# Eighteen input chunks of a state-space mixer computed as nine pairs of seven half-width products, with the residual parked in DRAM meanwhile

## The chip, the cores and the metric

The kernel runs on one core of one Trainium2 chip, in float32 throughout. The metric is the device time of one execution in microseconds (us). Three executions of the kernel before took 2984.93, 2986.44 and 2988.70 us; the median, 2986.44 us, is what the change is measured against.

## The reference, cut to what matters

Two blocks are chained on 512 tokens of width 1024. The first is a mixer (a gated convolution beside a state-space branch) followed by a mixture of 64 experts, the second is two attention layers. The change touches the mixer of the first block only:

```python
n1 = _rmsnorm(h, norm1_g[i]) * (1.0 + sc1) + sh1          # h is the residual
glu_in, z, xbc, dt_raw, gate_in = jnp.split(n1 @ w_in, cuts, axis=-1)
xbc = jax.nn.silu(_causal_dwconv(xbc, ssm_conv_w, ssm_conv_b))   # 4 taps
xs, bm, cm = jnp.split(xbc, [D_INNER, D_INNER + 512], axis=-1)
x = xs * dt                                               # in _ssd, per head
h = h + g1 * _mixer(n1, ...)
```

`xbc` has 3072 columns. The kernel computes it in 24 chunks of 128 columns: chunks 0 to 15 are `xs`, the last eight are `bm` and `cm`.

## The kernel before, in words

Activations are stored transposed: 128 partitions hold a slice of the width, the free axis holds the 512 tokens. `nT` is the normed input (8 slices of 128x512), `xT` the residual, `ring` three slots of 2 MB through which SyncE (SP) streams all weights in a fixed list `slabs` (built at L244 to L305). Each entry names the semaphore and the count at which the slot it occupies may be overwritten; the loop at L2060 issues the loads in that order and waits, in order, for the slot three entries back. Of the slabs in this stage six hold four input chunks each, and four in between hold columns of `w_ada`, which VectorE (DVE) multiplies by hand (`ada_product`, L2830) to get the modulation vector.

Every engine has its own program, written out by hand, and runs it strictly in order; `wait_ge` stops an engine until a semaphore has reached a count. For the input chunks the programs are:

- TensorE (PE), the loop at L2327. For chunk c it multiplies 8 weight blocks of 128x128 with the 8 slices of `nT` into one PSUM bank, 5 + c % 3. Ahead of chunk 4 it computes the cumulative sums of the decay (results in banks 1 to 4). After chunk c it transposes chunk c - 5 (`xs_turn`, L2316), into bank 0 or 1 in turn; after chunks 9, 13, 17 and 21 it sums four columns of a finished modulation product (`later_columns`, L2266).
- ScalarE (ACT), the loop at L2611. It copies the chunk from PSUM to `XP` (three buffers), applies silu to the convolved chunk before it, and in between takes sines for position tables and copies the cumulative sums to `LS` and `RR`.
- DVE, the loop at L2849. For chunk c: four convolution taps from `XP` into `CA`, then `xdt(c - 6)`, which multiplies the transposed chunk by dt (L2822), then two steps of `ada_product`.
- GpSimd (POOL) has nothing but three DMA issues in this stage: two position tables, after the sines, and `rr_d` (L2132), the store of `RR`.

A transposition needs the bank that the multiplication two chunks back has read. That wait stands in `xs_turn`:

```python
pe.wait_ge(S("xbc_done"), c + 1)
if c >= 2:
    pe.wait_ge(S("xdt_ready"), c - 1)
```

Other projections of the kernel (the state-space output, the conv branch, the second block) are already computed in pairs by `seven_products` (L1961). Two chunks of 128 columns and a width of 1024 make 2x2 blocks, the tokens are split in halves of 256, and seven half-width products of sums replace eight. POOL makes four sums of weight blocks (`pair_matrix_sums`, L2005), DVE four groups of sums of `nT` once per input (`column_sum`, L838). ACT copies PSUM halves out twice (`pair_first_copy` L2014, after product 1; `pair_second_copy` L2020, after product 5). DVE puts the pair together (`pair_combine`, L2024); its last addition needs all seven products:

```python
dve.wait_ge(S("fp"), 7 * n + 6)
...
dve.wait_ge(S("fp"), 7 * n + 7)
dve.tensor_tensor(v3(PS[:, yb_, :], THALF), v3(PS[:, yb_, :], THALF), pu, ALU.add).then_inc(S("combined"), 1)
```

Later in the mixer three pairs of the conv gate also read `nT`. Their sums of `nT` are made right before them, by eight DVE instructions (`first_sums`, `right_sums`, L3012 to L3015), into `CVT`. DVE then scales the mean (L3018), centres the conv branch (L3020) and goes on; ACT squares each centred slice (`v_square`, L2714) before it turns to the first pair's copies.

## Time and profile before

| | |
|---|---|
| median of three runs | 2986.44 us |
| the profiled execution | 2975.56 us |
| its span, first to last instruction | 2973.5 us |
| TensorE busy | 2680.6 us, 90% of the span |
| VectorE busy | 1822.5 us, 61% |
| ScalarE / GpSimd busy | 628.1 / 635.2 us, 21% each |
| mean granted TensorE clock | 0.968 of full speed |

The profiled execution is one execution on its own: its span is 2.1 us shorter than its time, and its time is 10.9 us under the median. Times inside the trace count from the first instruction. "Busy" adds up the instructions of an engine; an instruction's line number is that of a helper where one helper issues them all (L2233 is every plain matmul, L1971 every half-width product). A float32 matmul shows up as two records, so 8 matmuls are x16. In the trace the input chunks run from 43 to 230 us, the conv gate pairs from 699 to 762 us, and the experts from 0.9 to 1.8 ms.

### The profile page before, as it was taken

Reading aid. Unit: us, or ns where it says so; the run is one execution under the profiler, and the core shown is the slowest. Engines: PE = TensorE matmul, PEld = TensorE weight load, DVE = VectorE, ACT = ScalarE, POOL = GpSimd, SP = SyncE. Lnnn points to the kernel's source line nnn. Section 1 sums busy time; section 2 is a strip of 40 time slices with the busy share of each in tenths; the row PEclk is TensorE's granted clock in tenths of the full one; section 3 lists DMA queues with packets and bytes.
Section 4 is the critical chain, followed back from the end, with each engine's and each line's share of the span. In section 5 each row is a group of like instructions: output and inputs, shape, how many; then the busy total and the mean of one; then the engine's idle time right before and its main releaser. Section 6 shows DMA issues by size and latency. Waiting matters only on the chain.

```text
span 2973.5 us, 54265 instructions
## 1 busy us (share of the span) xinstructions
PE 2680.6 (90%) x22266; PEld 1745.2 (59%) x22267; DVE 1822.5 (61%) x3266; ACT 628.1 (21%) x1262; POOL 635.2 (21%) x631
## 2 busy tenths in 40 slices
PE   7997999999999877777777778999899999998998
PEld 3444444577875544444444444766568877755687
DVE  4567599627658766666666667833564548246544
ACT  3118102101220000000000002313453113144420
POOL 2005102224430000000000004120264541204642
PEclk9999999999999999999999999999999999999999
DMA  8346222134259999999999995311003222200120
GB/s 237 123 159 247 87 74 85 57 114 167 67 226 398 428 428 428 429 428 429 428 429 428 429 428 215 120 66 57 1 1 114 85 86 102 85 29 1 45 98 29
DMA packets 118825, 586.40 MB, mean 197 GB/s; under 512 B 8900, under 2 KB 27940, under 8 KB 92980
## 3 DMA queue, kind: packets, MB, share of 16 engines
q1 hardware_dynamic: 116432, 583.20, 48.9%
q0 software_dynamic: 848, 1.21, 0.8%
q8 instruction: 78, 1.28, 0.2%
q10 hardware_dynamic: 1428, 0.40, 0.1%
q14 instruction: 39, 0.32, 0.0%
HBM read 581.95 MB, written 2.83 MB: 197 GB/s over the span
## 4 chain that ended last, share of the span: by engine, by line
PE 61%; DMA 28%; DVE 10%; issue 1%; ACT 1%; SPq 0%; DVEq 0%; ACTq 0%
PE PS L2233 27%; DMA S<-in_w 26%; PE PS L1971 24%; PE PS L1035 7%; DVE NTT L1710 1%; PE PS L1283 1%; DVE RSTD L1666 1%; DMA ring<-decay_rows 1%; DVE NTT L774 0%; DVE S L1753 0%; DVE PS L1849 0%; DVE NTT L2894 0%; DVE tri L2845 0%; DMA ring<-in_w_in 0%; DVE S L3020 0%
## 5 line engine op out<-in xcount | busy, mean ns | idle before, releaser
L2233 PE MATMUL PS<-NTT,ring 128*128 128x512 f32 x1248 | 548.0, 596 | 6.1 <-DMA ring<-in_w_in 2.6
L2233 PEld LDWEIGHTS PS<-NTT,ring 128*128 128x128 f32 x1248 | 235.0, 191 | 292.0 <-issue 279.7
L675 DVE SCALAR_TENSOR_TENSOR xT<-PS,MOD,xT 128x512 f32<-128x512 f32 x520 | 354.3, 744 | 20.0 <-PE PS L2233 20.0
L2233 PE MATMUL PS<-S,SQ 128*32 128x128 f32 (+1 forms) x4352 | 204.5, 342 | 93.1 <-DMA S<-in_w 91.0
L2233 PE MATMUL PS<-NTT,SQ 128*32 128x128 f32 (+1 forms) x4800 | 225.3, 338 | 33.6 <-DMA NTT<-in_w 28.6
L2233 PEld LDWEIGHTS PS<-S,SQ 128*32 128x32 f32 x4352 | 128.7, 117 | 187.6 <-DMA S<-in_w 133.5
L1971 PE MATMUL PS<-NTT,ring 128*128 128x256 f32 x928 | 224.9, 388 | 11.8 <-ACT PAIR L2018 9.5
L2233 PEld LDWEIGHTS PS<-NTT,SQ 128*32 128x32 f32 x4800 | 150.5, 117 | 115.9 <-DMA NTT<-in_w 41.0
L961 POOL TENSOR_SCALAR NTT<-xT,AD 128x512 f32<-128x512 f32 x4 | 6.5, 1634 | 941.0 <-DVE xT L675 941.0
L2233 PE MATMUL PS<-NTT,LS 32*128 32x512 f32 (+1 forms) x1060 | 204.4, 621 | 1.7 <-DVE xT L675 1.2
L1971 PEld LDWEIGHTS PS<-NTT,ring 128*128 128x128 f32 x928 | 178.9, 194 | 44.9 <-ACT PAIR L2018 9.4
L2029 DVE TENSOR_TENSOR NTT<-PAIR,PS 128x256 f32<-128x256 f32 x46 | 19.4, 422 | 283.7 <-PE PS L1971 283.6
L2233 PE MATMUL PS<-ring,SQ 128*32 128x128 f32 (+1 forms) x3360 | 132.4, 310 | 60.1 <-DMA ring<-in_w 59.7
L2961 DVE SCALAR_TENSOR_TENSOR S<-S,COL 128x512 f32<-128x512 f32 x240 | 171.0, 784 | 0.0
L1971 PE MATMUL PS<-S 128*128 128x256 f32 x712 | 165.1, 379 | 0.0
L1971 PE MATMUL PS<-S,ring 128*128 128x256 f32 x696 | 164.5, 381 | 0.0
L2233 PEld LDWEIGHTS PS<-ring,SQ 128*32 128x32 f32 x3360 | 94.3, 113 | 112.6 <-DMA ring<-in_w 86.2
L1971 PEld LDWEIGHTS PS<-S 128*128 128x128 f32 x712 | 135.3, 190 | 18.4
L1971 PEld LDWEIGHTS PS<-S,ring 128*128 128x128 f32 x696 | 130.6, 190 | 22.4 <-issue 5.4
L2007 POOL TENSOR_TENSOR S<-ring 128x512 f32<-128x512 f32 (+1 forms) x49 | 56.1, 1145 | 404.2 <-PE PS L1971 276.9
L1026 POOL TENSOR_SCALAR NTT<-NTT,DT 128x128 f32<-128x128 f32 (+3 forms) x128 | 76.9, 611 | 296.5 <-DVE NTT L1854 295.9
L1971 PE MATMUL PS<-NTT,S 128*128 128x256 f32 x600 | 138.0, 380 | 0.0
(468 smaller groups left out, 4041.0 us busy)
## 6 DMA issues: line engine op xcount, KB each, us to landing
S<-in_w SPq DMA_DIRECT2D x87, 2048.0 KB, 40.9
ring<-in_w SPq DMA_DIRECT2D x63, 2048.0 KB, 41.2
NTT<-in_w SPq DMA_DIRECT2D x42, 2048.0 KB, 41.2
ring<-in_w_in SPq DMA_DIRECT2D x40, 2048.0 KB, 7.8
ring<-in_w_ada SPq DMA_DIRECT2D x12, 2048.0 KB, 11.1
NTT<-decay_rows SPq DMA_DIRECT2D x20, 640.0 KB, 5.5
ring<-in_w_ssm_out SPq DMA_DIRECT2D x4, 2048.0 KB, 8.3
ring<-in_cmp_w SPq DMA_DIRECT2D x4, 2048.0 KB, 8.4
```

The lines of the kernel that those rows point to most:

```text
L675: return dve.scalar_tensor_tensor(out=xT[:, k, :], in0=PS[:, bank, :], scalar=MOD[:, 40 + k:41 + k], in1=xT[:, k, :], op0=ALU.mult, op1=AL ...
L961: pool.tensor_scalar(nT[:, k, :], xT[:, k, :], entry_gain(L, k), None, ALU.mult) \
L1026: pool.tensor_scalar(PB[:, u % 4, b, 0:n], PB[:, u % 4, b, 0:n], RS[:, u % 4, b:b + 1], GT[:, t, g0:g0 + 1], ALU.mult, ALU.mult).then_inc( ...
L1035: return pe.matmul(o, l, r, start=start, stop=stop, skip_group_check=True)
L1283: m = pe.transpose(PS[:, 4 + b, P * j:P * j + P], PB[:, u % 4, b, P * j:P * j + P], ident[:, :])
L1666: ln(dve.reciprocal(RSTD[:, 0:cols_], RSTD[:, 0:cols_]))
L1710: ln(dve.tensor_tensor(tmp[to], src[of], sin[of], ALU.mult))
L1971: m = pe.matmul(to, lhs[:, i, :], rhs[:, i, :], start=start and i == 0, stop=False, skip_group_check=True)
L2007: pool.tensor_tensor(s_[0], a21, a22, ALU.add).then_inc(S("matrix_sum"), 1)
L2029: ln(dve.tensor_tensor(u_, PAIR1, PS[:, zb, 0:THALF], ALU.add))
L2233: return pe.matmul(o, l, r, start=start, stop=stop)
L2961: dve.scalar_tensor_tensor(out=VB[:, c, :], in0=UB[:, c, k:k + T], scalar=w_, in1=VB[:, c, :], op0=ALU.mult, op1=ALU.add) \
```

## The change

Chunks 0 to 3 (`SINGLE`) and 22, 23 (`CLOSING`) stay single. Chunks 4 to 21 become nine pairs (`XBCP`) of `seven_products`, numbers 0 to 8; all later pairs are renumbered. Pair q holds chunks c0 = 4 + 2q and c0 + 1. Its banks alternate between 5, 6 and 7, 3; product Z (the sixth) always goes to bank 4.

The sums of `nT` need 16 KB per partition. They take the place of `xT` (`TS`): SP stores `xT` to DRAM behind the load of the third input slab and loads it back behind the fifth slab of the conv branch, ahead of the four pairs that add to it. The sums are made once, after the taps of chunk 2, and the conv gate's pairs read the same ones, so the eight instructions at L3012 go away. The weight sums lie in `SQ`, `RSTD` and in place in the ring (`one_set_sums`, as the state-space output had it). The release counts of the input slabs go by pairs. On ACT the silus of a pair stand between the next pair's two PSUM copies; the sines come after chunk 3.

```diff
+        XBC57, XBCU = v3(TAIL[:, 10496:11008], 256), v3(TAIL[:, 7180:7692], 256)
+        XBC_BANKS, XBC_Z = ((5, 6), (7, 3)), 4
 SP, in the loop over slabs
+                if i == XBC_AT[2]:
+                    sp.wait_ge(S("norm_scaled"), AFTER["n1_scaled"] + KD)
+                    sp.wait_ge(S("square_used"), KD)
+                    sp.dma_start(residual_d, xT_[:, :]).then_inc(S("x_landed"), 16)
+                if i == CO_AT[4]:
+                    sp.wait_ge(S("x_landed"), 32)
+                    sp.wait_ge(S("fp"), 7 * (MIX0 + 3))
+                    sp.dma_start(xT_[:, :], residual_d).then_inc(S("x_landed"), 16)
 POOL, after the position tables
+            xbc_sums(0)
             pool.wait_ge(S("scalar_milestone"), AFTER["cums_copied"] + 2)
             pool.dma_start(rr_d, RR[0:HEADS, :]).then_inc(S("rr_stored"), 16)
+            for q in range(1, XBCP):
+                xbc_sums(q)
             pool.wait_ge(S("small_landed"), 176)
+            pool.wait_ge(S("combined"), 2 * XBCP)
+        def one_set_sums(pool, n, blocks, s_):
+            (a11, a12), (a21, a22) = blocks
+            if n:
+                pool.wait_ge(S("fp"), 7 * (n - 1) + 2)
+            pool.tensor_tensor(s_[0], a21, a22, ALU.add).then_inc(S("matrix_sum"), 1)
+            pool.wait_ge(S("matrix_sum"), 4 * n + 1)
+            if n:
+                pool.wait_ge(S("fp"), 7 * (n - 1) + 6)
+            pool.tensor_tensor(s_[1], s_[0], a11, ALU.subtract).then_inc(S("matrix_sum"), 1)
...
 PE
+            cumulative_sums()
+            pe.wait_ge(S("scalar_milestone"), AFTER["cums_copied"] + 2)
+            for q in range(XBCP):
+                c0 = SINGLE + 2 * q
+                blocks, s_ = xbc_pair(q)
+                landed(pe, XBC_AT[c0 // 4])
+                seven_products(pe, q, xbc_bank(c0), xbc_bank(c0 + 1), XBC_Z, blocks, s_, 4, nT, fourth(TS), sum_counts(0),
+                               (S("xbc_evac"), c0 if q < 2 else c0 - 2), (None, 0))
+                for c in (c0, c0 + 1):
+                    if 5 <= c < 5 + KI:
+                        xs_turn(c - 5)
+                    if c in ADA_COLUMNS_AT:
+                        later_columns(ADA_COLUMNS_AT[c])
+            for c in range(KX - CLOSING, KX):
+                pe.wait_ge(S("xbc_evac"), KX - 2 * CLOSING)
+                xbc_product(c)
 ACT
+            act.wait_ge(S("table_step"), TABLE_STEPS)
+            act.activation(RTM[:, 0:NA], RTM[:, 0:NA], ACT.Sin).then_inc(S("table_step"), 1)
+            act.activation(PANG[:, 0:NA], PANG[:, 0:NA], ACT.Sin).then_inc(S("table_step"), 1)
+            act.wait_ge(S("rr_stored"), 16)
+            for q in range(XBCP):
+                c = SINGLE + 2 * q
+                pair_first_copy(act, q, xbc_bank(c))
+                if q:
+                    xbc_silu(c - 2)
+                pair_second_copy(act, q, xbc_bank(c + 1), XBC57)
+                xbc_silu(c - 1)
+                for e in range(2):
+                    act.wait_ge(S("combined"), 2 * q + e + 1)
+                    xbc_copy(c + e)
 DVE
+            for c in range(SINGLE):
...
+                xbc_taps(c)
+                if c == 2:
+                    dve.wait_ge(S("n1_ready"), KD)
+                    dve.wait_ge(S("x_landed"), 32)
+                    first_sums(TS, nT)
+                    right_sums(0, TS, nT, 0, 2)
+                    right_sums(0, TS, nT, 2, 5)
+            for q in range(XBCP):
+                c0 = SINGLE + 2 * q
+                pair_combine(dve, link, q, xbc_bank(c0), xbc_bank(c0 + 1), XBC_Z, XBC57, XBCU)
+                for c in (c0, c0 + 1):
+                    if 5 <= c <= 20:
+                        ada_product(2 * (c - 5))
+                        ada_product(2 * (c - 5) + 1)
+                    xbc_taps(c)
+                    if 6 <= c < 6 + KI:
+                        xdt(c - 6)
+            for c in range(KX - CLOSING, KX):
+                xbc_taps(c)
...
-            first_sums(CVT, nT)
-            right_sums(0, CVT, nT, 0, 2)
-            right_sums(0, CVT, nT, 2, 5)
+            dve.wait_ge(S("x_landed"), 48)
             for p in range(7, MIXP):
                 combine(p)
```

`xs_turn`, `xdt` and `later_columns` themselves are unchanged.

## Rows read from the trace of the kernel before

**Rows 1.** The page, part 1: busy time, share of the span, instructions.
```profile
PE 2680.6 (90%) x22266; PEld 1745.2 (59%) x22267; DVE 1822.5 (61%) x3266; ACT 628.1 (21%) x1262; POOL 635.2 (21%) x631
```

**Rows 2.** Waits from 76 to 235 us: who waited for whom, us, times, longest.
```profile
PE PS L2233 <- ACT NTT L2645: 4.4, 1, 4.4
```

**Rows 3.** Timeline of TensorE, input chunks: start, us, what [idle before <-releaser].
```profile
81.99 14.00 PE L2233 MATMUL PS<-NTT,ring 128*128 128x512 f32 x32
...
110.44 0.60 PE L2324 MATMUL PS<-ident,S 128*128 128x128 f32 x4
110.87 7.03 PE L2233 MATMUL PS<-NTT,ring 128*128 128x512 f32 x16
117.74 0.60 PE L2324 MATMUL PS<-ident,S 128*128 128x128 f32 x4
```

**Rows 4.** Timeline of TensorE, two half-width products of a later pair.
```profile
749.90 1.89 PE L1971 MATMUL PS<-S,ring 128*128 128x256 f32 x8
751.63 1.89 PE L1971 MATMUL PS<-NTT,ring 128*128 128x256 f32 x8
```

**Rows 5.** Timeline of ScalarE around the cumulative sums and the second sine.
```profile
82.38 1.21 ACT L2641 ACTIVATE NTT<-PS 32x1280 f32<-32x1280 f32 x1
83.49 0.70 ACT L2645 ACTIVATE S<-NTT,COL 128x512 f32<-128x512 f32 x1
...
90.20 0.65 ACT L2637 ACTIVATE NTT<-NTT 128x543 f32<-128x543 f32 x1
```

**Rows 6.** Timeline of GpSimd: its stores in this stage.
```profile
91.14 0.58 POOL L2128 DMA_DIRECT2D angle_tables<-NTT  x1 [46.01 <-ACT NTT L2637]
...
92.26 0.52 POOL L2132 DMA_DIRECT2D decay_rows<-NTT  x1
```

**Rows 7.** Groups by form, 740 to 815 us: GpSimd's weight sums (count | busy, mean ns).
```profile
L2007 POOL TENSOR_TENSOR NTT<-ring 128x512 f32<-128x512 f32 x6 | 7.7, 1278 | 40.7 <-PE PS L1971 40.7
```

**Rows 8.** DMA issues from 76 to 96 us: count, KB, us to landing.
```profile
ring<-in_w_in SPq DMA_DIRECT2D x1, 2048.0 KB, 7.6
...
decay_rows<-NTT POOLq DMA_DIRECT2D x1, 160.0 KB, 3.6
```

**Rows 9.** Timeline of SyncE: issue of the third input slab.
```profile
76.53 0.37 SPq L2069 DMA_DIRECT2D ring<-in_w_in  x1
```

**Rows 10.** Windows of 1 us while 2 MB of output are stored (last column GB/s).
```profile
2969.00:2970.00 1.00, 0.00 (x0) 0.00 (x0) 1.00 (x2) 0.00 (x0) 0.00 (x0) 1.00 1.02 410
```

**Rows 11.** Timeline of VectorE, one input chunk.
```profile
103.96 0.49 DVE L2866 TENSOR_SCALAR NTT<-NTT,COL 128x512 f32<-128x512 f32 x1 [3.27 <-ACT NTT L2632]
104.48 2.33 DVE L2868 SCALAR_TENSOR_TENSOR NTT<-NTT,COL 128x512 f32<-128x512 f32 x3
106.73 0.68 DVE L2825 TENSOR_TENSOR S<-PS,DT 128x512 f32<-128x512 f32 x1
107.33 1.53 DVE L2845 SCALAR_TENSOR_TENSOR NTT<-ring,COL,NTT 128x512 f32<-128x512 f32 x2
```

**Rows 12.** Timeline of VectorE, end of a pair and its next instruction.
```profile
751.90 0.70 DVE L2035 TENSOR_TENSOR PS<-PS,NTT 128x512 f32<-128x512 f32 x1
752.51 8.94 DVE L843 TENSOR_TENSOR S<-S 128x512 f32<-128x512 f32 x8
```

**Rows 13.** Timeline of VectorE, modulation steps while GpSimd makes weight sums.
```profile
720.74 10.80 DVE L2845 SCALAR_TENSOR_TENSOR tri<-ring,COL,tri 128x512 f32<-128x512 f32 x7
```

**Rows 14.** Timeline of TensorE, two places after an idle stretch.
```profile
43.10 9.86 PE L2233 MATMUL PS<-NTT,ring 128*128 128x512 f32 x16 [2.61 <-DMA ring<-in_w_in]
...
720.77 3.55 PE L1971 MATMUL PS<-NTT,ring 128*128 128x256 f32 x8 [3.19 <-ACT PAIR L2018]
```

**Rows 15.** Windows: PE, PEld, DVE, ACT, POOL busy, then PEclk, DMA share, GB/s.
```profile
720.70:724.20 3.50, 3.43 (x9) 2.74 (x10) 3.39 (x3) 0.02 (x1) 3.36 (x3) 0.55 0.00 0
```

**Rows 16.** Timeline of TensorE and VectorE, the mean of the conv branch.
```profile
706.24 1.02 PE L2233 MATMUL PS<-NTT,ones 128*128 128x512 f32 x2
...
709.37 0.68 DVE L3018 TENSOR_SCALAR SQ<-PS 128x512 f32<-128x512 f32 x1
```

More of the change, by code:

```diff
@@ L202, in build, with xbc_pair, xbc_bank @@
         SSM57, SSMU = v3(SQ_[:, 0:512], 256), v3(SQ_[:, 512:1024], 256)
+        TS = xT_[:, :].rearrange("p (q k t) -> p q k t", q=4, k=4)
+        XBC57, XBCU = v3(TAIL[:, 10496:11008], 256), v3(TAIL[:, 7180:7692], 256)
+        XBC_BANKS, XBC_Z = ((5, 6), (7, 3)), 4
+        residual_d = nc.dram_tensor("residual", [P, KD * T], F32).ap()
+        def xbc_pair(q):
+            c = SINGLE + 2 * q
+            w, c0 = v3(slot(XBC_AT[c // 4]), 512), P * (c % 4)
+            blocks = [[w[:, 4 * h:4 * h + 4, c0 + P * n:c0 + P * n + P] for h in range(2)] for n in range(2)]
+            return blocks, (v3(SQ_[:, 0:512], P), v3(SQ_[:, 512:1024], P), blocks[1][0], v3(RSTD[:, :], P))
+        def xbc_bank(c):
+            return 5 + c % 3 if c < SINGLE else XBC_BANKS[(c - SINGLE) // 2 % 2][c % 2]
         SSM_BANKS = ((4, 5, 6), (7, 0, 1))
@@ L1136, in proj_products @@
                         pe.wait_ge(S("rstd_root"), RTB + RTL * L + 1)
-                    seven_products(pe, MIXP + SSMP + NPAIR * L + q, xb_, yb_, 5, blocks, s_, 4, nT, tuple(TP[:, r] for r in range(4)),
+                    seven_products(pe, LAYER0 + NPAIR * L + q, xb_, yb_, 5, blocks, s_, 4, nT, tuple(TP[:, r] for r in range(4)),
                                    tuple((S("proj_sum"), KD * L + v) for v in (2, 6, 4, 8)), (None, 0), (None, 0),
@@ L2325, in xs_turn, with xbc_product, cumulative_sums @@
                 m.then_inc(S("transposed"), 1)
-            for c in range(KX):
+            def xbc_product(c):
+                w = v3(slot(XBC_AT[c // 4]), 512)
+                for k in range(KD):
+                    if c == 0:
+                        pe.wait_ge(S("n1_ready"), k + 1)
+                    m = mm(PS[:, xbc_bank(c), :], w[:, k, P * (c % 4):P * (c % 4) + P], nT[:, k, :], k == 0, k == KD - 1)
+                m.then_inc(S("chunk_product"), 1)
+            fourth = lambda t_: tuple(t_[:, q] for q in range(4))
+            sum_counts = lambda base: tuple((S("dve_sum"), base + v) for v in (2, 7, 6, 8))
+            def cumulative_sums():
+                pe.wait_ge(S("vector_milestone"), AFTER["ad_ready"] + 1)
+                for t in range(NT):
+                    mm(PS[:, 1, 32 * t:32 * t + 32], tri[:, 0:P], AD[:, t, :], True, True)
+                    mm(PS[:, 1, P + 32 * t:P + 32 * t + 32], below[:, :], AD[:, t, :], True, True)
+                    mm(PS[0:HEADS, 2, P * t:P * t + P], AD[:, t, :], tri[:, 0:P], True, True)
+                for i in (0, 1, 2):
+                    for m_ in range(i + 1, NT):
+                        o0 = OFF[i] + P * (m_ - i - 1)
+                        m = mm(PSF[0:HEADS, 1024 + o0:1024 + OFF[i] + OFFW[i]], AD[:, m_, :],
+                               tri[:, 0:P * (NT - m_)], m_ == i + 1, m_ == NT - 1)
+                m.then_inc(S("dt_sums"), 1)
+            for c in range(SINGLE):
                 if c == 1:
@@ L2515, in mix_products @@
                     pe.wait_ge(S("h_ready"), 2 * (p - 8))
-                seven_products(pe, SSMP + p, b, b + 1, zb, blocks, s_, 4, B, sums_, sum_waits, first_half, second_half)
-            fourth = lambda t_: tuple(t_[:, q] for q in range(4))
-            sum_counts = lambda base: tuple((S("dve_sum"), base + v) for v in (2, 7, 6, 8))
+                seven_products(pe, MIX0 + p, b, b + 1, zb, blocks, s_, 4, B, sums_, sum_waits, first_half, second_half)
             gate_chunk(0)
@@ L2609, in _, with xbc_silu, xbc_copy @@
                 act.activation(nT[:, k, :], nT[:, k, :], ACT.Identity, bias=MOD[:, k:k + 1]).then_inc(S("n1_ready"), 1)
-            for c in range(KX + 1):
+            def xbc_silu(c):
+                act.wait_ge(S("xbc_conv"), c + 1)
+                dst = XS[:, c, :] if c < KI else BC[:, c - KI, :]
+                act.activation(dst, CA[:, c % 2, :], ACT.Silu, bias=COL[:, C_SCB + c:C_SCB + c + 1]) \
+                    .then_inc(S("xbc_done"), 1)
+            def xbc_copy(c):
+                if c >= 3:
+                    act.wait_ge(S("xbc_conv"), c - 2)
+                act.activation(XP[:, c % 3, SSM_K - 1:SSM_K - 1 + T], PS[:, xbc_bank(c), :], ACT.Copy) \
+                    .then_inc(S("xbc_evac"), 1)
+            for c in range(SINGLE):
                 if c == 1:
@@ L2873, in _ @@
                         i_.then_inc(S("xbc_conv"), 1)
-                if 6 <= c < 6 + KI:
-                    xdt(c - 6)
-                if 5 <= c <= 20:
-                    ada_product(2 * (c - 5))
-                    ada_product(2 * (c - 5) + 1)
+            for c in range(SINGLE):
+                if c == 1:
+                    dve.wait_ge(S("dt_sums"), 2)
+                    dve.wait_ge(S("small_landed"), 80)
+                    dve.tensor_tensor(DT, v3(PS[:, 0, 0:P], HEADS), DTB[:, None, :].to_broadcast([P, NT, HEADS]), ALU.add) \
+                        .then_inc(S("vector_milestone"), 1)
+                    dve.wait_ge(S("scalar_milestone"), AFTER["dt_soft"] + 3)
+                    link(dve.scalar_tensor_tensor(out=DT_[:, :], in0=DT_[:, :], scalar=0.0, in1=LS[:, 0:P],
+                                                  op0=ALU.max, op1=ALU.add))
+                    dve.wait_ge(S("scalar_milestone"), AFTER["a_exp"] + 1)
+                    dve.scalar_tensor_tensor(out=AD, in0=DT, scalar=-1.0, in1=ALG[:, None, :].to_broadcast([P, NT, HEADS]),
+                                             op0=ALU.mult, op1=ALU.mult).then_inc(S("vector_milestone"), 1)
+                xbc_taps(c)
[15 more added lines that the diff above has]
+                        xdt(c - 6)
+            for c in range(KX - CLOSING, KX):
+                xbc_taps(c)
             dve.wait_ge(S("ada_cols"), ADA_LATE)
@@ L2986, in _ @@
                 b, yb_, zb = SSM_BANKS[q % 2]
-                pair_combine(dve, link, q, b, yb_, zb, SSM57, SSMU)
+                pair_combine(dve, link, XBCP + q, b, yb_, zb, SSM57, SSMU)
                 for e in range(2):
```

211 lines of the change are left out of this document (89 added, 122 removed).

## The prediction

> **What bounds the kernel now.** The page comes first: TensorE is busy for 90% of the span and VectorE for 61% [rows 1], so saved multiplications can save time, if nothing takes their place. Next, the stage of the change. Over all of it TensorE waited once, 4.4 us at its very end [rows 2]: chunks and transpositions run back to back, and the stage lasts as long as its matmuls. One product of a chunk takes 117.74 - 110.87 = 6.87 us, a chunk with its turn 117.74 - 110.44 = 7.30 us [rows 3]. Last, VectorE's order for one chunk [rows 11]: taps, the multiplication by dt, two modulation steps, and 3.27 us of idling before the next chunk's copy. VectorE has slack here, but only because TensorE is always a chunk ahead of it.
>
> **The products.** Eighteen chunks cost 18 x 6.87 = 123.7 us now. A half-width product starts 751.63 - 749.90 = 1.73 us after the one before [rows 4], so nine pairs cost 63 x 1.73 = 109.0 us, or 12.1 us each against 13.74. That is -14.7 us, all of it on the path.
>
> **The first pair's start.** Chunk 4 now starts at 81.99 [rows 3]. Pair 0 first waits for ACT's copy of the cumulative sums (83.6 [rows 5]). Product 3 then needs ACT's first copy, and ACT stands before that at a wait for the store of `RR`, which POOL issues only after four weight sums, which stand behind the table stores, which wait for the sines. In numbers: the silu behind the copy ends at 84.2, two sines of 0.65 at 85.5 [rows 5]; POOL follows 0.3 us later and spends 1.1 us on the table stores (92.26 - 91.14 [rows 6]), to 86.9; four sums of 1.28 [rows 7] end at 92.0; the store lands 3.6 us after its issue [rows 8], 95.6; a 256-wide copy of about 0.4 us (an estimate from 0.70 for 512 [rows 5]) and the handover give 96.3. Five products follow, to 105.0, where the two chunks ended at 95.7. Net +9.2, so the waiting is 9.2 + 1.6 = 10.8; I add 1.0 for a restart at half rate that hides in part under it: **+11.8**.
>
> The residual's way is shorter. The third slab is issued at 76.5 and lands 7.6 us later [rows 8, 9]; 2 MB at the 410 GB/s of the output's store [rows 10] take 5.1 us more, to about 89.3, and two of the eight sums of `nT`, 1 to 1.7 us each beside POOL, let product 2 go at 92, ahead of ACT's copy. If only this way counted, the term would be 7; if POOL's sums are slowed to 1.6 us and the store of `RR` lands late behind the residual's 2 MB, 15.
>
> **Pair 1** takes other banks than pair 0, but waits for six evacuations, so for both copies of pair 0. Handover 751.90 - 751.63 = 0.27, the last addition 752.51 - 751.90 = 0.61 [rows 4, 12], one more copy and handover 0.9, less the turn beside it (7.30 - 6.87 = 0.43): **+1.3**. Later pairs wait for the pair two back, which is long evacuated.
>
> **The second turn of each pair** is the large term. After pair q TensorE turns chunks c0 - 5 and c0 - 4. The second needs `xdt_ready` at c0 - 5, so the multiplication by dt of chunk c0 - 6, and VectorE's loop has that behind `pair_combine(q)`, the two modulation steps and the taps of chunk c0 of the same pair. Before, this stood a chunk back, beside a running product. Now the last addition waits for product 7, so nothing covers the chain, and behind the turn all of pair q + 1 is queued on TensorE, with no product that it could do first. The chain from the end of product 7: 0.27 + 0.61, modulation 1.53, taps 106.73 - 103.96 = 2.77, dt 0.68 [rows 11, 12], 5.9 us in all with the handover. The copy of chunk c0 hides beside the last addition and the modulation steps.
>
> In the same stretch POOL makes three weight sums, released by product 6, so 1.73 us ahead: 3 x 1.28 reaches at least 2.1 us into the chain. Beside such sums a modulation step took 10.80 / 7 = 1.54 us [rows 13] instead of 1.53 / 2 = 0.77 [rows 11]. From the 0.9 us at which the steps begin, that is some 1.1 us more (0 if they miss each other, 2 if the taps are caught too). The Trainium skill (SBUF — State Buffer, section Who interferes with whom) says that a VectorE instruction with two SBUF inputs contends with a GpSimd one that reads SBUF, and one with at most one does not; by it the modulation steps and three of four taps are open to this, the multiplication by dt, which reads PSUM, is not. Rows 13 agree.
>
> A chain of 7.0, in which the first turn runs, and the second turn's 0.43 behind it: a pair takes 12.1 + 7.4 = 19.5 us where two chunks took 14.6. The waiting is 19.5 - 14.6 + 1.6 = 6.5 us. It happens in pairs 1 to 7: pair 0 has one turn, with no such wait, and pair 8's only turn needs pair 7. **7 x 6.5 = +45.5**.
>
> **The clock.** After idling 2.61 us TensorE's next chunk took 9.86 us where 7.03 is usual; after 3.19 us a product took 3.55 instead of 1.89 [rows 3, 4, 14], at a granted 0.55 of full speed over that stretch [rows 15], so mostly at 1.2 of its 2.4 GHz. These restarts cost 2.8 and 1.7 us, mean 2.2. An idle stretch of over 6 us in every pair is longer than either: **7 x 2.2 = +15.4**. The trace shows no idle stretch that repeats like this, so the term lies between 0 and 20. The Trainium skill (TensorE: Matmul & The Clock Gate, section HAM oscillation — how this bites in real kernels) speaks against this change: a loop whose waits let the clock fall pays the slow restart in every round, not once. By that rule the sum is as here; were it paid only once, it would be 13 less.
>
> **Pair 8.** Behind its turn stands `later_columns`, which needs the two modulation steps of chunk 20, behind pair 8's combine: 0.9 + 1.5 - 0.4 = **+2.0**. In pairs 2, 4 and 6 this wait ends inside the chain.
>
> **The conv gate.** The mean's matmul ended at 707.3, but VectorE scaled it at 709.37, after the eight sums [rows 16]. Without them centring, squares and the first pair's copies come 2.1 us sooner, and the 3.19 us wait [rows 14] shrinks. More isn't had: after that pair TensorE waits for the last modulation row, whose steps end at 731.5 [rows 13] and move by the same 2.1. **-2.1** (0 to -2.2).
>
> **Nothing for the rest.** SP: the slab behind the store waits for pair 1 anyway; the reload has four pairs of 12 us before its first use; slabs of later pairs are released by modulation steps two pairs ahead of their use, 19 us against 7.6 [rows 8]. POOL's sums for pair q + 1 are done within the chain. VectorE's own work in a pair, some 12 us, fits into 19.5. The last two chunks cover VectorE's backlog, so the 4.4 us [rows 2] stay.
>
> **Sum:** -14.7 + 11.8 + 1.3 + 45.5 + 15.4 + 2.0 - 2.1 = +59.2 us. The profiled execution (2975.56, span 2973.5) would become 3035; it stands 10.9 us under the median, so on the median I say **3046 us**, slower by 2%.
>
> **Rivals.** (1) Not slower: the second turn does not wait. If its dt multiplication were done before product 7 ends, the last two big terms vanish: 59.2 - 45.5 - 15.4 = -1.7, 2985 us. For it: this same wait was always met before [rows 2]. It decides from 1.1 us of wait and restart per pair: (6.0 + 1.7) / 7. Against it: the order in VectorE's program, which puts taps of the same pair ahead. Chance 0.05. (2) The wait is there, but the clock holds and POOL does not disturb: 59.2 - 15.4 - 7.7 = +36, 3022 us. For it, rows 14 have only single events; against it, the idle stretch is twice as long as they show. Chance 0.15. (3) The start is worse: the store of `RR`, which gates ACT and with it every copy, queues behind the residual's 2 MB, and the restarts cost 2.8 each: 3 + 4 more and up to 7 of POOL's disturbance, 3060 us. Chance 0.10. That products are not saved at all is excluded by the code: 28 half-width matmuls replace 16 full ones in a pair.
>
> **Numbers.** The forecast's case has 0.70. Its own bounds are 3030 to 3058. The range goes from 3018 (case 2 with a start of 7) to 3062. A measurement of this kernel can tell about 0.2%, 6 us, from no change: faster 0.03 and same 0.03 share case 1 and what I missed; slower 0.94.
>
> **What would show it.** In the profile after: seven idle stretches of TensorE of some 6.5 us, each before a 128x128 transposition and released by VectorE's multiplication by dt, 21 to 22 us apart; a granted clock near half behind each; product 3 of pair 0 at about 96 us; the stage's end some 61 us later than now. Wrong: if the turns follow product 7 without a gap (case 1), if the clock stays full (case 2), or if the longest wait of TensorE is at pair 0 (case 3).

## The result and the profile after

The kernel after takes **3055.22 us** (median of four runs, 3051.96 to 3058.90). Four runs of the kernel before beside it gave 2986.89 us (2984.93 to 2988.70). The ratio is **1.0229, with a 95% interval of 1.0212 to 1.0247**: 68.3 us slower between the medians, where the forecast was 59.2 slower and 3046 us.

The page first. TensorE now takes 2703.7 us where [rows 1] had 2680.6, although half-width products replaced full ones:

```profile
PE 2703.7 (88%) x22482; PEld 1811.0 (59%) x22483; DVE 1855.9 (61%) x3311; ACT 636.0 (21%) x1280; POOL 687.4 (22%) x667
```

In the stage of the change alone it is 155.6 us for 148.2 (80.86 to 302.53 us, before 81.99 to 234.56), at a granted clock of 0.84 where it was 0.99; most of the rest of the rise lies in the second block, told of below. Work that was saved has become work at half speed, and more than that, waiting. The next view is the waits from 76 to 300 us (who waited for whom, total, times, longest), against the single 4.4 us of [rows 2]:

```profile
PE PS L2366 <- DVE S L2904: 48.4, 7, 6.9
...
DVE xT L861 <- DMA residual<-xT: 16.0, 1, 16.0
...
ACT PAIR L2049 <- DMA decay_rows<-NTT: 9.4, 1, 9.4
...
PE PS L1989 <- DVE xT L861: 7.4, 1, 7.4
...
PE PS L1989 <- ACT NTT L2677: 2.5, 1, 2.5
...
PE PS L2275 <- DVE NTT L2924: 1.9, 1, 1.9
```

L2366 is the transposition `xs_turn` and L2904 the multiplication by dt, so the first line is the second turn of pairs 1 to 7: seven waits of 6.9 us, which is the term that the forecast named as its largest. The stage begins where the cumulative sums end (81.99 before [rows 3]; 82.44 - 1.58 = 80.86 after, from the first row below) and ends where the state-space output starts. That start came at 234.56 before and comes at 302.53 after, as TensorE's timelines have it, so the stage grew from 152.6 to 221.7 us, by 69.1. This is about the whole difference of the medians.

**Pair 0 and pair 1.** TensorE's timeline (start, us, what, idle before and its releaser), where [rows 3] had chunks back to back:

```profile
82.44 1.99 PE L1989 MATMUL PS<-NTT,ring 128*128 128x256 f32 x8 [1.58 <-ACT NTT L2702]
91.83 3.70 PE L1989 MATMUL PS<-xT,SQ 128*128 128x256 f32 x8 [7.41 <-DVE xT L861]
95.37 1.89 PE L1989 MATMUL PS<-NTT,ring 128*128 128x256 f32 x8
...
104.01 0.60 PE L2366 MATMUL PS<-ident,S 128*128 128x128 f32 x4
107.07 1.97 PE L1989 MATMUL PS<-NTT,ring 128*128 128x256 f32 x8 [2.46 <-ACT NTT L2677]
```

Product 2 waits 7.41 us for VectorE's sums of `nT` (into the place of `xT`) and then runs at half rate, 3.70 us instead of 1.89. Product 3 follows at 95.37. Behind the pair's turn TensorE waits another 2.46 us for the copies of pair 0. What the sums waited for, and what ACT's first copy waited for, stands in the DMA issues from 76 to 96 us (KB, us to landing) and in ACT's timeline:

```profile
residual<-xT SPq DMA_DIRECT2D x1, 2048.0 KB, 13.3
...
decay_rows<-NTT POOLq DMA_DIRECT2D x1, 160.0 KB, 2.3
```

```profile
93.45 0.38 ACT L2049 ACTIVATE PAIR<-PS 128x256 f32<-128x256 f32 x1 [9.36 <-DMA decay_rows<-NTT]
```

The residual is issued at 75.81 and lands at 89.1; product 2 goes at 91.83. ACT's copy is done by 93.8, while product 2 is still running.

**One round.** Pair 1's last product, its two turns and the first product of pair 2 on TensorE:

```profile
117.50 1.89 PE L1989 MATMUL PS<-xT,ring 128*128 128x256 f32 x8
119.23 0.60 PE L2366 MATMUL PS<-ident,S 128*128 128x128 f32 x4
126.74 1.09 PE L2366 MATMUL PS<-ident,S 128*128 128x128 f32 x4 [6.91 <-DVE S L2904]
127.62 2.82 PE L1989 MATMUL PS<-NTT,ring 128*128 128x256 f32 x8
```

The same stretch on VectorE, from the combine to the multiplication by dt:

```profile
117.77 0.42 DVE L2060 TENSOR_TENSOR NTT<-PAIR,PS 128x256 f32<-128x256 f32 x1 [3.48 <-PE PS L1989]
118.23 1.13 DVE L2062 TENSOR_TENSOR NTT<-NTT 128x256 f32<-128x256 f32 x1
119.39 0.43 DVE L2063 TENSOR_TENSOR PS<-PS,NTT 128x256 f32<-128x256 f32 x1
119.74 1.04 DVE L2064 TENSOR_TENSOR NTT<-NTT 128x256 f32<-128x256 f32 x1
120.81 0.70 DVE L2066 TENSOR_TENSOR PS<-PS,NTT 128x512 f32<-128x512 f32 x1
121.42 1.81 DVE L2924 SCALAR_TENSOR_TENSOR NTT<-ring,COL,NTT 128x512 f32<-128x512 f32 x2
123.15 0.48 DVE L2946 TENSOR_SCALAR NTT<-NTT,COL 128x512 f32<-128x512 f32 x1
123.66 2.33 DVE L2948 SCALAR_TENSOR_TENSOR NTT<-NTT,COL 128x512 f32<-128x512 f32 x3
125.91 0.68 DVE L2904 TENSOR_TENSOR S<-PS,DT 128x512 f32<-128x512 f32 x1
```

VectorE doesn't idle here: combine, modulation, taps and dt run end to end, and TensorE waits through all of them. POOL's three weight sums lie beside the first half:

```profile
117.81 1.27 POOL L2040 TENSOR_TENSOR SQ<-SQ,ring 128x512 f32<-128x512 f32 x1 [5.64 <-PE PS L1989]
119.16 1.33 POOL L2042 TENSOR_TENSOR RSTD<-ring,SQ 128x512 f32<-128x512 f32 x1
120.45 1.44 POOL L2043 TENSOR_TENSOR ring<-ring 128x512 f32<-128x512 f32 x1
```

And the windows behind two of the seven waits (busy time of PE, PEld, DVE, ACT, POOL, then granted clock, DMA share, GB/s):

```profile
126.70:130.20 3.50, 3.46 (x12) 3.06 (x13) 3.36 (x6) 0.00 (x0) 0.00 (x0) 0.60 0.03 6
171.60:175.10 3.50, 3.46 (x11) 2.95 (x12) 3.36 (x6) 0.00 (x0) 0.00 (x0) 0.50 0.00 0
```

At 0.50 of full speed TensorE is at 1.2 of its 2.4 GHz for the whole window; windows of the same length behind all seven waits have 0.50 to 0.60. Seven rounds, from the end of pair 1's last product to that of pair 8's, take 159.87 us (119.23 to 279.10 in the timeline).

**The conv gate.** Its first wait fell from 3.19 [rows 14] to 1.19, but TensorE's timeline shows what happened next:

```profile
786.94 1.99 PE L1989 MATMUL PS<-NTT,ring 128*128 128x256 f32 x8 [1.19 <-ACT PAIR L2049]
...
797.85 1.24 PE L2275 MATMUL PS<-ones,NTT 128*128 128x1 f32 x8 [2.02 <-DVE tri L2924]
...
805.92 3.29 PE L1989 MATMUL PS<-NTT,ring 128*128 128x256 f32 x8
```

The third row of three is the product behind the last modulation row. TensorE waits 2.02 us for that row, where it was 0.32, and then runs at half rate; the window over it has a granted clock of 0.54, where the same stretch before had 0.76:

```profile
797.80:805.90 8.10, 8.05 (x34) 7.07 (x35) 3.50 (x7) 0.00 (x0) 1.43 (x2) 0.54 1.01 383
```

Before, TensorE fell to half rate behind the row too, but later:

```profile
731.68 1.02 PE L2233 MATMUL PS<-ones,NTT 128*128 128x1 f32 x8 [0.32 <-DVE tri L2845]
...
734.35 1.54 PE L2233 MATMUL PS<-ones,tri 128*128 128x1 f32 x8
...
737.60 3.62 PE L1971 MATMUL PS<-NTT,ring 128*128 128x256 f32 x8
```

There the granted clock was 1.00 up to 734.3 and 0.56 from then to 737.6; now it is 0.66 in the first 2.2 us of the row and 0.50 after. The offset to before is 68.0 us at the start of the state-space output, 66.2 at the gate (786.94 - 720.77) and at the modulation row (797.85 - 731.68), 68.3 at 805.92 (737.60 before), and 67.8 where both are at full rate again (810.78, before 743.00): of the 1.8 us won, all but 0.2 is lost again behind the row.

The span of this execution is 3055.4 us, 81.9 longer than the profiled one before; of the 13 us beyond the stage 10.5 come in the second block, for example where 28 matmuls at L1053 take 6.53 us instead of 4.11. The profiled execution before is 10.9 us under its median and this one 1.9 above, 12.8 together, so the medians, which differ by 68.3, don't show them, and I leave them out.

### The profile page after: what moved, and what is told of

It is laid out like the page before. It is cut to its first block, busy times and chain, and to the rows that moved or that the text cites. A ratio compares the mean times of both kernels' runs of the same rounds, so it can differ in the third digit from the quotient of the medians.

```text
span 3055.4 us, 54883 instructions
## 1 busy us (share of the span) xinstructions
PE 2703.7 (88%) x22482; PEld 1811.0 (59%) x22483; DVE 1855.9 (61%) x3311; ACT 636.0 (21%) x1280; POOL 687.4 (22%) x667
## 4 chain that ended last, share of the span: by engine, by line
PE 59%; DMA 28%; DVE 11%; issue 2%; ACT 1%; SPq 0%; DVEq 0%; ACTq 0%
PE PS L1989 27%; DMA S<-in_w 26%; PE PS L2275 22%; PE PS L1053 8%; PE PS L1301 1%; DVE NTT L1728 1%; DVE RSTD L1684 1%; DMA ring<-in_w_ada 1%; DVE NTT L2948 1%; DMA ring<-decay_rows 0%; DVE NTT L2062 0%; DMA residual<-xT 0%; DVE NTT L792 0%; DVE S L1771 0%; DVE NTT L2064 0%
## 5 line engine op out<-in xcount | busy, mean ns | idle before, releaser
L2275 PE MATMUL PS<-NTT,ring 128*128 128x512 f32 x960 | 424.4, 601 | 5.6 <-ACT NTT L2666 2.2
L2275 PEld LDWEIGHTS PS<-NTT,ring 128*128 128x128 f32 x960 | 183.0, 192 | 232.5 <-issue 221.6
L1989 PE MATMUL PS<-NTT,ring 128*128 128x256 f32 x1072 | 267.3, 396 | 13.7 <-ACT PAIR L2049 7.3
L1989 PEld LDWEIGHTS PS<-NTT,ring 128*128 128x128 f32 x1072 | 211.9, 200 | 52.7 <-issue 11.0
L2060 DVE TENSOR_TENSOR NTT<-PAIR,PS 128x256 f32<-128x256 f32 x55 | 23.2, 421 | 346.6 <-PE PS L1989 346.5
```

The source lines that it names most:

```text
L1989: m = pe.matmul(to, lhs[:, i, :], rhs[:, i, :], start=start and i == 0, stop=False, skip_group_check=True)
L2060: ln(dve.tensor_tensor(u_, PAIR1, PS[:, zb, 0:THALF], ALU.add))
L2275: return pe.matmul(o, l, r, start=start, stop=stop)
```

## The experiments

Ten kernels ran, each beside the kernel before on the same chip. Ratios are to that; where small differences count, I read the trace's own distances.

**1. Where does the second turn's wait come from?** Two edits, one on each side of the wait. The first lets TensorE turn each chunk one chunk later:

```diff
-                    if 5 <= c < 5 + KI:
-                        xs_turn(c - 5)
+                    if 6 <= c < 6 + KI:
+                        xs_turn(c - 6)
```

> The transpositions behind a pair go back by one chunk: after pair q TensorE turns chunks c0 - 6 and c0 - 5, so that the second needs a multiplication by dt that belongs to pair q - 1. Theory (the wait is made by the order in VectorE's program): the seven waits of 6.9 us before the second turn vanish. In pairs 2, 4 and 6 the sum of the modulation columns, which then stands uncovered, waits 2 us instead. Of 49.5 us of waiting and 17.1 us of restarts about 6 stay: 55 to 61 us faster than the changed kernel, 2994 to 3000 us. Rival A (VectorE is the next bound): combine, modulation, taps and dt of a pair take some 14.6 us beside GpSimd's sums, more than the 13 us of TensorE's pair, so the wait only shrinks, to 1 or 2 us in each pair: 40 to 50 us faster. Rival B (the wait has another cause, such as the copies on ScalarE): less than 10 us faster.

The second leaves TensorE alone and moves only the multiplication of the chunk that the second turn needs, on VectorE, ahead of the combine:

```diff
             for q in range(XBCP):
                 c0 = SINGLE + 2 * q
+                if q:
+                    xdt(c0 - 6)
                 pair_combine(...)
...
-                    if 6 <= c < 6 + KI:
+                    if c > c0 and 6 <= c < 6 + KI:
                         xdt(c - 6)
```

> TensorE's program is as in the change; on VectorE alone the multiplication by dt of chunk c0 - 6 goes ahead of the pair's combine, where VectorE waits for TensorE anyway. Theory (the order on VectorE alone makes the wait): no wait before the second turn is left, and the time is that of the run with the turns moved back, 3011 us, within 6 us. The sum of the modulation columns still waits uncovered in pairs 2, 4, 6 and 8, 13 us in all. Rival (moving the turns helped in another way): over 3025 us.

They gave 3011.32 us (3007.26 to 3017.82; 1.0095, 1.0061 to 1.0130) and 3012.21 us (3004.96 to 3014.26; 1.0098, 1.0077 to 1.0119): 43 us under the change by the medians, some 40 by the ratios, for either edit. In neither does a turn wait for more than 0.6 us, so what it waited for was the place of dt in VectorE's program. Of the 67 us that the seven waits and restarts cost together, 60 to 65% came back, less than the 55 to 61 us that were expected of the first. Most of the rest is in the waits of the first of the two kernels:

```profile
PE PS L2275 <- DVE NTT L2924: 13.0, 4, 3.7
```

and, for one of the four, in its timeline:

```profile
169.78 1.87 PE L2275 MATMUL PS<-ones,NTT 128*128 128x1 f32 x8 [3.68 <-DVE NTT L2924]
171.51 3.74 PE L1989 MATMUL PS<-NTT,ring 128*128 128x256 f32 x8
```

`later_columns` stands behind the turns of every other pair and waits for modulation steps behind the combine. In the change these waits end inside the turn's (only pair 8's shows, 1.9 us); with the turn's gone, three of 3.7 us come out beside pair 8's 2.0, each with a restart of its own, where the expectation had 2 us and no restart. With the restarts (1.73 for 0.82 and 3.70 to 3.76 for 1.89) the three cost some 19 us. They stand behind steps on VectorE, so rival A, by which VectorE is the next bound, has the size right (40 to 50 us), though not the place.

**2. Is the restart a cost of its own?** Between the two turns of pairs 1 to 7 TensorE multiplies the identity by a part of `nT` into an unused half bank, 14 times, so it is busy while it would wait. Nothing reads the result.

```diff
                 for c in (c0, c0 + 1):
+                    if c == c0 + 1 and 1 <= q < 8:
+                        pe.wait_ge(S("combined"), 2 * q + 1)
+                        for i in range(14):
+                            pe.matmul(PS[:, 4, THALF:T], ident[:, :], nT[:, 0, 0:THALF], start=True, stop=True, skip_group_check=True)
                     if 5 <= c < 5 + KI:
```

> Fourteen matmuls of 128x256 that nobody reads are put between the two turns of pairs 1 to 7, about 6 us of work inside the wait of 6.9. The wait for VectorE is as long as before, only filled. Theory (the restarts at half rate are a cost of their own): the clock stays at full speed, every first product takes 1.9 us instead of 2.8 to 3.8, and the kernel is 7 x 2.4 = 17 us faster, about 3038 us. Rival (the slow first products come from something else than the idle stretch, or the fill moves the chain): within 4 us of the changed kernel, or slower.

3035.59 us (3031.57 to 3043.42; 1.0178, 1.0143 to 1.0213). The timeline of the same place as above:

```profile
118.43 6.31 PE L2416 MATMUL PS<-NTT,ident 128*128 128x256 f32 x28
125.29 0.63 PE L2366 MATMUL PS<-ident,S 128*128 128x128 f32 x4 [0.55 <-DVE S L2908]
125.75 1.89 PE L1989 MATMUL PS<-NTT,ring 128*128 128x256 f32 x8
```

The second turn comes 125.29 - 117.77 = 7.52 us after the end of the last product, as in the change (126.74 - 119.23 = 7.51), but the product behind it takes 1.89 us and not 2.82. The wait is as long and the restart is gone: 15 us by the ratios, 20 by the medians, around the 17 that the trace of the change gives (below); by the traces the stage is 16.9 us shorter (204.75 for 221.67). Work that nobody needs paid for itself.

**3. What does POOL add to the chain?** Its sums for the next pair wait until the multiplication by dt is done (for pair 1, until pair 0 is combined):

```diff
             if n:
                 pool.wait_ge(S("fp"), 7 * (n - 1) + 6)
+            if n == 1:
+                pool.wait_ge(S("combined"), 2)
+            elif 1 < n < XBCP:
+                pool.wait_ge(S("xdt_ready"), 2 * n - 3)
```

> GpSimd's second, fourth and third weight sum for pair q + 1 wait until VectorE's chain of pair q is through, so nothing runs beside combine, modulation and taps of the first chunk. Theory (GpSimd's sums lengthen the chain by 1.6 us, from 5.9 to 7.5): the waits before the second turn shrink from 6.9 to about 5.3 us, and pair 1's first wait from 2.5 to about 1.3: 10 to 13 us faster, about 3043 us. Rival (the chain is long by itself): no change; or the sums come too late for product 4 and TensorE waits for them: slower.

3042.99 us (3042.25 to 3048.07; 1.0199, 1.0167 to 1.0231). Its waits, and the start of VectorE's chain in pair 1:

```profile
PE PS L2370 <- DVE S L2908: 37.2, 7, 5.3
```

```profile
118.68 0.42 DVE L2066 TENSOR_TENSOR NTT<-NTT 128x256 f32<-128x256 f32 x1
...
119.48 0.41 DVE L2068 TENSOR_TENSOR NTT<-NTT 128x256 f32<-128x256 f32 x1
...
120.56 1.53 DVE L2928 SCALAR_TENSOR_TENSOR NTT<-ring,COL,NTT 128x512 f32<-128x512 f32 x2
```

Without POOL beside them the two additions `NTT<-NTT` take 0.42 and 0.41 us instead of 1.13 and 1.04, and the modulation steps 1.53 instead of 1.81. That is 0.71 + 0.63 + 0.28 = 1.62 us, and the wait is shorter by (48.4 - 37.2) / 7 = 1.60. Pair 1's wait falls too, from 2.46 to 1.15 us. Together 7 x 1.6 + 1.3 = 12.5 us; the time fell by 12.2 by the medians and by 9 by the ratios. The trace's own stage is only 7.7 us shorter (213.96 for 221.67), since in this execution the restarts of the seven rounds took 3.6 us more and pair 0 another 1.1; so the waits are settled, and the agreement with the medians is in part luck.

**4. What gates the start?** Two chains lead to pair 0: the residual's store, which frees the place of VectorE's sums, and the store of `RR`, which ACT awaits before its copy. Three kernels speed up the one, the other, or both. First the residual, stored one slab sooner in SP's list:

```diff
-                if i == XBC_AT[2]:
+                if i == XBC_AT[1] + 1:
                     sp.wait_ge(S("norm_scaled"), AFTER["n1_scaled"] + KD)
```

> The residual is stored behind the modulation slab ahead of the third input slab, so some 30 us sooner, and the sums of nT no longer wait for it. By the prediction's reading (the store of the decay rows gates ScalarE's first copy, and the residual's way is hidden under that): product 3 of pair 0 stays where it is, within 1 us, and the time changes by no more than 2 us. By the profile of the changed kernel (product 2 waited 7.4 us for VectorE's sums, and the restart at half rate followed): product 2 starts some 6 us sooner, product 3 still needs the copy, and 1.5 to 3 us are gained. If neither the copy nor the sums gate it, 8 us or more.

Second the store of `RR`, ahead of POOL's four sums:

```diff
-            xbc_sums(0)
             pool.wait_ge(S("scalar_milestone"), AFTER["cums_copied"] + 2)
             pool.dma_start(rr_d, RR[0:HEADS, :]).then_inc(S("rr_stored"), 16)
+            xbc_sums(0)
```

> Of the kernel after only this: POOL issues the store of RR ahead of pair 0's four sums. The prediction's step (ACT's first copy, held by that store, gates the start alone): product 3 starts some 4 to 5 us sooner and the time is 4 to 7 us under the kernel after, about 3050. The theory from the trace after and from e4 (two chains end within 1 us of each other, the copy behind the store of RR and the sums behind the residual, and the start waits for both): product 2 still waits 7 us for VectorE's sums, pair 0 still ends about 23 us behind the cumulative sums, and the time stays within 2 us of the kernel after, 3055.

Third, both edits:

> Two waits of the first pair are taken away at once: the residual is stored some 30 us sooner, and the store of the decay rows goes ahead of GpSimd's four sums. Each way alone gated the pair at about the same time (product 2 by the sums of nT, product 3 by ScalarE's copy), so removing one of them changed nothing. Theory: with both gone the pair waits for GpSimd's first sums only; from the end of the cumulative sums to the end of pair 0 it takes 16 to 18 us instead of 23.2, and 5 to 8 us are gained, about 3048 us. Rival (a third wait at the same time): 22 us or more, no gain.

The one alone gave 3055.34 us (3044.95 to 3062.22; 1.0224, 1.0185 to 1.0263), the other 3055.32 (3052.73 to 3062.15; 1.0239, 1.0207 to 1.0272): neither moves anything. Their times alone are too wide to tell 2 us, but by the traces pair 0 ends 24.0 and 23.4 us behind the cumulative sums, against 23.2 in the change. Both together gave 3045.07 (3041.43 to 3049.47; 1.0211, 1.0187 to 1.0235). With the residual early, the second row of TensorE's timeline shows the other chain at the gate:

```profile
88.42 1.99 PE L1989 MATMUL PS<-xT,SQ 128*128 128x256 f32 x8 [2.42 <-POOL SQ L2036]
95.01 3.78 PE L1989 MATMUL PS<-NTT,ring 128*128 128x256 f32 x8 [4.59 <-ACT PAIR L2049]
```

With the store of `RR` early, the residual's chain holds as before:

```profile
92.91 3.48 PE L1989 MATMUL PS<-xT,SQ 128*128 128x256 f32 x8 [7.92 <-DVE xT L861]
```

From the end of the cumulative sums to the end of pair 0 it is 23.2 us in the change and 18.7 with both edits (98.40 - 79.74). 18.7 is a little over the expected 16 to 18: product 2 still waits 2.94 us, for POOL's first sum, and then takes 3.48. The 4.5 us agree with the ratios (5, though their intervals overlap); the medians differ by 10, more than the trace can place. Two chains that end within 1 to 2 us of each other: to shorten one shows nothing.

**5. Does the stage gain what the products save, once nothing waits?** First all the orders at once: both edits of the start, dt and the modulation steps of chunk c0 ahead of the combine, and pair 1 free of pair 0's copies:

```diff
+                if q:
+                    xdt(c0 - 6)
+                    ada_product(2 * (c0 - 5))
+                    ada_product(2 * (c0 - 5) + 1)
                 pair_combine(...)
                 for c in (c0, c0 + 1):
-                    if 5 <= c <= 20:
+                    if c > c0 and c <= 20:
...
-                    if 6 <= c < 6 + KI:
+                    if c > c0 and 6 <= c < 6 + KI:
...
-                               (S("xbc_evac"), c0 if q < 2 else c0 - 2), (None, 0))
+                               (S("xbc_evac"), c0 if q < 1 else c0 - 2), (None, 0))
```

> The start as in the run with both its waits removed, dt ahead of the combine, the modulation steps of chunk c0 ahead of it too, and pair 1 waits for four evacuations instead of six. No wait of the change is left that is made by order alone. Theory (VectorE beside GpSimd is the next bound, some 14.4 us a pair against TensorE's 13.0): the saved products are mostly eaten, 2983 to 2995 us, no difference from the kernel before that is clear, and TensorE waits 1 to 1.5 us in each pair. Rival (TensorE stays the bound): the whole saving of 14.7 us shows, less 4 for the start: about 2977 us.

Then, on top, the last tap moved from VectorE to ACT, straight from PSUM:

```diff
                 act.activation(XP[:, c % 3, SSM_K - 1:SSM_K - 1 + T], PS[:, xbc_bank(c), :], ACT.Copy)
+                if c >= 2:
+                    act.wait_ge(S("xbc_done"), c - 1)
+                act.activation(CA[:, c % 2, :], PS[:, xbc_bank(c), :], ACT.Copy, scale=COL[...])
...
-                link(dve.tensor_scalar(CA[:, c % 2, :], XP[:, c % 3, 0:T], w_[0], None, ALU.mult))
-                for k in range(1, SSM_K):
+                for k in range(SSM_K - 1):
```

> As the run with all orders mended, and ScalarE makes the last convolution tap straight from PSUM, so VectorE has three taps in place of four, 1.0 us less a pair. If VectorE is the bound: 6 to 9 us faster than that run. If TensorE is: no change between the two.

And on top of that, POOL's first sums ahead of its two table stores:

```diff
-            pool.wait_ge(S("table_step"), TABLE_STEPS + 2)
-            pool.dma_start(tables_d[0], RTM[:, 0:NA]).then_inc(S("pos_landed"), 16)
-            pool.dma_start(tables_d[1], PANG[:, 0:NA]).then_inc(S("pos_landed"), 16)
...
             xbc_sums(0)
+            pool.wait_ge(S("table_step"), TABLE_STEPS + 2)
+            pool.dma_start(tables_d[0], RTM[:, 0:NA]).then_inc(S("pos_landed"), 16)
+            pool.dma_start(tables_d[1], PANG[:, 0:NA]).then_inc(S("pos_landed"), 16)
```

> POOL's four sums of pair 0 stand ahead of the wait for the sines and of the two table stores, otherwise as e8. Theory (the start is two chains, and POOL's place in its program is what is left of them): POOL's first sum runs from about 80.8, right behind the store of RR, instead of 86.0; product 2 follows product 1 without the 3.1 us wait and at full rate, pair 0 ends some 4 us sooner and the time is 3 to 5 us under e8, about 2973. Rival (the sums only uncover another wait, the residual's landing or ACT's copy of pair 0): product 2 or 3 waits for VectorE's sums of normed rows or for ACT's first copy instead, the restart stays, and the time is within 1.5 us of e8.

| kernel | median, us | runs | ratio to before | cumulative sums to state-space output, us |
|---|---|---|---|---|
| before | | | 1 | 152.6 |
| after | 3055.22 | 4 | 1.0229 (1.0212 to 1.0247) | 221.7 |
| orders | 2982.64 | 10 | 0.9997 (0.9983 to 1.0011) | 153.7 |
| and a tap to ACT | 2977.21 | 10 | 0.9979 (0.9965 to 0.9993) | 144.2 |
| and sums ahead of the tables | 2973.10 | 12 | 0.9963 (0.9947 to 0.9978) | 139.8 |

The run with all orders ended at the lower edge of what VectorE as the next bound was expected to give (2983 to 2995). Between the start and the old 4.4 us at the end its waits are at VectorE's modulation steps, and there are two more of 0.6 and 0.9 us at ACT's copies:

```profile
PE PS L2275 <- DVE NTT L2924: 3.3, 3, 1.1
```

With one tap less on VectorE both kinds are gone and the stage is 9.5 us shorter, so VectorE was the bound there; the time fell by 5.4, just under the 6 to 9 expected. The sums ahead of the tables brought 4.4 us in the stage and 4.1 by the medians, as expected.

In the last one TensorE's timeline at the start has no wait but the copy of the cumulative sums, and no product is slow:

```profile
82.41 1.99 PE L1989 MATMUL PS<-NTT,ring 128*128 128x256 f32 x8 [1.58 <-ACT NTT L2706]
84.53 1.99 PE L1989 MATMUL PS<-xT,SQ 128*128 128x256 f32 x8
86.36 1.89 PE L1989 MATMUL PS<-NTT,ring 128*128 128x256 f32 x8
```

Its waits from 76 to 228 us are this 1.6 and the old 4.4 at the end. The stage is 12.8 us shorter than before; products less the 1.6 would be 14.7 - 1.6 = 13.1. The kernel before had no wait but the 4.4 to lose in this stage [rows 2], so the gain is the products'. The whole kernel is faster than before by 0.4%, and the products' saving was real all along.

## Why the prediction was right, and where its terms were off

By the steps of the forecast, in us, with what the trace of the change and the runs measured:

| step | forecast | measured | from |
|---|---|---|---|
| products | -14.7 | -14.7 | 1.73 apart, as in [rows 4] |
| start of pair 0 | +11.8 | +11.0 | 104.01 - 80.86 - 13.74 + 1.6 |
| pair 1's wait | +1.3 | +2.5 | 2.46 |
| second turn, seven times | +45.5 | +49.5 | 7.07 each: 126.74 - 119.23, less the first turn's 0.44 |
| restarts behind it | +15.4 | +17.2 | the rest of the seven rounds, 2.5 each |
| pair 8's wait | +2.0 | +1.9 | waits |
| restart behind that | none | +1.7 | closing chunks 15.7 for 14.0 |
| conv gate | -2.1 | -0.2 | offsets 68.0 and 67.8 |
| sum | +59.2 | +68.9 | the stage grew by 69.1, less 0.2 at the gate; medians: +68.3 |

The restarts are what is left of the seven rounds: 159.87, less 7 x 12.97 for seven products and two turns, 3 x 0.8 for the modulation sums of pairs 2, 4 and 6, and 49.5 of waiting. The forecast had the direction, the stage and the order of the terms; it is 9.7 us short of the measured sum, of which the second turn has 4.0, the restarts 1.8 and 1.7, the gate 1.9 and pair 1 1.2, less 0.8 too much at the start and 0.1 at pair 8. Its signs came: seven waits of 6.9 us (6.5 forecast), product 3 at 95.37 (96), the stage's end 68.0 us later (61). The waits stand 21.4 to 24.2 us apart and not 21 to 22, since the restarts differ and pairs 2, 4 and 6 have the modulation sums besides.

**The second turn** was the mechanism, at its place, in the pairs named, released by dt; its two edits in experiment 1 settle that. The chain of 5.9 us was right to the tenth: with POOL out of the way the second turn stands 125.60 - 119.68 = 5.92 us behind the last product. The term that was mis-sized is the 1.1 us for POOL beside it: 1.6. That it came so near is in part luck: only 0.28 of the 1.6 is at the modulation steps, where the forecast had put all of it, and 1.34 is at the combine. The forecast had looked for the contention from 0.9 us on, where the modulation steps begin. It missed that the combine itself has two additions with both inputs in SBUF, which run beside POOL's sums and take 1.13 and 1.04 us instead of 0.42. The rule cited there (the Trainium skill, SBUF — State Buffer, section Who interferes with whom) covers them: L2062 and L2064 read SBUF twice and are slowed, L2063 and L2066, which read PSUM once, are not (0.43 and 0.70 beside the same sums). The trace agrees with the rule; it was not applied to every instruction of the chain. Each of the two additions ends 0.28 or 0.29 us after the sum on POOL that was running when it began (119.36 and 119.08, 120.78 and 120.49 in the rows above), so what it pays is the rest of that sum. The prediction's wording is too wide in one place: that section of the Trainium skill excepts the modes of VectorE that take both its ports from what it says of one input, and in pair 0 the first tap, with one SBUF input, took 0.77 us beside POOL (at 106.20) for its usual 0.48. The same two additions make pair 1's wait 2.5 instead of 1.3, as experiment 3 shows.

**The clock** was paid in each of the seven rounds, 1.4 to 3.3 us and 2.5 on average, where [rows 14, 15] gave 2.2. The windows show a grant of 0.50 to 0.60, and experiment 2 takes the restart away while the wait stays. The Trainium skill (TensorE: Matmul & The Clock Gate, section HAM oscillation — how this bites in real kernels) says just this of waits inside a loop, and the seven rounds bear it out; rival 2, by which the clock would hold, is excluded. Missing was that pair 8's short wait has a restart too: 1.7 us in the closing chunks, behind 1.86 us of idling. The length of a wait alone does not tell: behind pair 1's 2.46 us the next product took 1.97.

**The start** had its size right (11.0 for 11.8) by a step that was named wrong. The forecast let ACT's copy, behind the store of `RR`, gate the pair alone and called the residual's way shorter. That way ran to its own numbers: landing 89.1 for 89.3, product 2 at 91.83 for 92. But product 2 then ran at half rate to 95.37, and the store of `RR` landed in 2.3 us instead of 3.6, so the copy was done before product 2 was. Experiment 4 shows two chains of one length. What decided between them is the restart of product 2 (3.70 for 1.89), most of which the forecast had hidden under the wait.

**The conv gate** gave 0.2 us. Its step was right as far as it went: VectorE scales the mean at 775.53, 66.2 us after its time before, so some 2 us sooner than the stage's 68.0, and the modulation steps move with it. What failed is the last clause of the step, that the gain is theirs to keep. The wait at the gate is short enough now that the pair's first product runs at full rate (1.99 for 3.55), so TensorE reaches the modulation row 1.7 us early and waits 2.02 us there. Behind the row it was slow before, too, but from 734.35 on; now it is slow from the row's start, so the row takes 8.07 us to the next product for 5.92. The slow stretch that was spared at the gate has come back there, and with it nearly all of the gain. This is read from the two traces; no run was made on it.

**Rival 1** (the turn doesn't wait, 2985 us) describes experiment 1, where the turn does not wait; yet the time is 3011 and not 2985, most of it since `later_columns` is late next, some 19 us with its restarts; the start's 13 us are in both. Rival 3's sign came by the letter, since the longest single wait of TensorE is the 7.41 us at pair 0 and not one of the 6.91. Its mechanism did not: the residual had landed 2.0 us before `RR`'s store was issued, and that store took 2.3 us.

## What to carry to other kernels

When work on a strictly ordered engine is regrouped from one to two items a round, look for the result that the other engine needs in the same round: a multiplication of 0.7 us, left behind the combine, cost 67 us, waits and restarts, in a change whose products save 15, and moving that one line on VectorE gave some 60% of it back. A long wait in a loop is to be priced with its restart, and a chain with every instruction that shares SBUF reads with another engine. Where a removed wait shows no gain, look for a second chain that ends at nearly the same time, and change both.

## What the hardware showed that I had not expected

- Idle stretches of 6.9 us cost TensorE 1.4 to 3.3 us more behind them, 2.5 on average, in each of seven rounds, and 14 matmuls whose result nobody reads, put into them, save that: the time fell by 15 to 20 us with nothing else changed.
- A 128x256 addition of two SBUF inputs on VectorE took 1.13 us beside a sum on POOL and 0.42 without, 2.7 times as long; the sums themselves took 1.27 to 1.44, where pair 0's first two took 1.27 and 1.26 while VectorE idled. In the fastest kernel these additions are as slow (1.05 and 1.04), and it costs nothing, since TensorE no longer waits for them.
- The same 160 KB store landed in 2.3 us after the change, issued 2.0 us after the 2 MB of the residual had landed, and in 3.6 before [rows 8]. In experiment 4's second kernel, where it is issued while the residual is still under way, it took 5.6.
